# A hybrid decoder layer on eight cores: the sample tile's mixing, the attention scores and the embedding products at other places in the order

**Profile.** One profiled execution on the slowest core, in us unless ns is written; L12 is line 12 of the kernel. 1 busy time (PEld: TensorE's weight loads), 2 busy tenths in 40 slices (PEclk: granted clock), 3 DMA queues, 4 the chain that ended last, 5 costly groups with the idle time before them and its releaser, 6 DMA issues.

```text
span 1826.1 us, 26519 instructions; the slowest of 8 cores (1820.0 to 1826.1 us)
## 1 busy us (share of the span) xinstructions
PE 1774.4 (97%) x9940; PEld 942.1 (52%) x9940; DVE 788.1 (43%) x1215; ACT 505.4 (28%) x935; POOL 133.9 (7%) x139
## 2 busy tenths in 40 slices
PE   5999999999899999999999999999999999999997
PEld 3464545444444556555555555565656564644443
DVE  6555415825523511242424151515151515167886
ACT  6645335645611410000000000000000000006787
POOL 1002221222000000000000000000000000000000
PEclk9999999999999999999999999999999999999999
DMA  9951587176564272534344343525243433476332
GB/s 265 245 118 36 164 205 145 34 141 105 168 154 65 42 125 47 87 53 76 64 69 70 61 79 53 87 47 91 48 83 57 72 67 65 77 140 121 92 86 92
DMA packets 66772, 177.91 MB, mean 97 GB/s; under 512 B 27476, under 2 KB 28884, under 8 KB 62808
## 3 DMA queue, kind: packets, MB, share of 16 engines
q0 software_dynamic: 28960, 108.60, 36.0%
q1 hardware_dynamic: 37400, 67.10, 11.7%
q10 hardware_dynamic: 288, 0.52, 0.1%
HBM read 259.90 MB, written 18.87 MB: 153 GB/s over the span
## 4 chain that ended last, share of the span: by engine, by line
PE 93%; DMA 3%; DVE 1%; ACT 1%; issue 1%; SPq 1%; ACTq 0%; DVEq 0%; POOLq 0%
PE pf L282 90%; DMA arena<-xp 2%; PE pf L287 1%; DMA arena<-w_k 1%; SPq L2478 0%; PE pf L462 0%; PE pf L450 0%; PE pf L390 0%; PE pf L483 0%; DMA arena<-arena 0%; PE pf L342 0%; SPq L2425 0%; PE pf L520 0%; DVE arena L1641 0%; PE pf L484 0%
## 5 line engine op out<-in xcount | busy, mean ns | idle before, releaser
L282 PE MATMUL pf<-arena 128*128 128x512 bf16 (+2 forms) x8904 | 1698.0, 353 | 7.8 <-DVE arena L1911 2.3
L282 PEld LDWEIGHTS pf<-arena 128*128 128x128 bf16 x8904 | 867.3, 98 | 814.1 <-issue 28.1
L1828 DVE TENSOR_TENSOR arena<-pf,arena 128x384 bf16<-128x384 f32 x132 | 73.6, 558 | 606.9 <-PE pf L282 606.9
L1127 ACT ACTIVATE arena<-pf 128x384 bf16<-128x384 f32 x132 | 64.8, 491 | 894.5 <-PE pf L282 894.5
L1838 DVE TENSOR_TENSOR arena<-pf,arena 128x512 f32<-128x512 f32 x396 | 271.5, 691 | 64.5 <-DVE arena L1838 50.9
L2294 POOL DMA_DIRECT2D arena<-w_f x44 | 30.9, 702 | 679.1 <-PE pf L282 650.1
L287 PE MATMUL pf<-arena 128*128 128x128 bf16 x556 | 42.2, 230 | 19.6 <-DVE arena L1486 9.1
L287 PEld LDWEIGHTS pf<-arena 128*128 128x128 bf16 x556 | 36.8, 103 | 28.9 <-issue 23.1
L1486 DVE SCALAR_TENSOR_TENSOR arena<-arena 128x2048 bf16<-128x2048 f32 x17 | 39.9, 2349 | 17.0 <-ACT arena L869 16.9
L1798 DVE TENSOR_TENSOR arena<-pf,arena 128x512 f32<-128x512 f32 x36 | 24.4, 688 | 44.9 <-PE pf L282 44.9
L2337 POOL TENSOR_TENSOR arena<-arena 128x1024 f32<-128x1024 f32 x16 | 30.5, 1905 | 135.2 <-ACT arena L974 135.2
(11 more groups left out here) (169 smaller groups left out, 823.0 us busy)
## 6 DMA issues: line engine op xcount, KB each, us to landing
arena<-w_f POOLq DMA_DIRECT2D x44, 1024.0 KB, 12.9
arena<-w_f POOLq DMA_DIRECT2D x11, 2048.0 KB, 16.0
arena<-xm SPq DMA_DIRECT2D x18, 1024.0 KB, 10.5
arena<-w_tok POOLq DMA_DIRECT2D x8, 2048.0 KB, 24.3
arena<-xp SPq DMA_DIRECT2D x8, 1024.0 KB, 18.3
arena<-st SPq DMA_DIRECT2D x16, 512.0 KB, 5.2
sso<-arena SPq DMA_DIRECT2D x16, 512.0 KB, 2.9
arena<-w_out POOLq DMA_DIRECT2D x4, 2048.0 KB, 22.0
```

Source lines behind the costliest of these rows:

```text
L282: mm = nc.tensor.matmul(o, lhsT=lhs(k), rhs=rhs(k), start=k == 0, stop=k == nk - 1)
L1127: nc.scalar.activation(out=m.sg[q % 2][:, 0:n], in_=src[:, 0:n], func=AF.Silu).then_inc(s.act_sg.mark(u, c, gi, drains=("f1", u, c, gi, 0) ...
L1828: nc.vector.tensor_tensor(out=m.hT[fb % 2][:, j, t0 * 128:t1 * 128], in0=src[:, 0:n], in1=m.sg[q % 2][:, 0:n], op=ALU.mult).then_inc(s.dve ...
```

**Starting point.**

| | us |
|---|---|
| time, median of 3 runs | 1830.7 (1827.73 to 2183.74) |
| the profiled execution's own time | 1827.18 |
| its span, slowest core (core 5) | 1826.1 |
| spans of the eight cores | 1820.0 to 1826.1 |
| TensorE busy | 1774.4 (97%) |
| VectorE busy | 788.1 (43%) |
| ScalarE busy | 505.4 (28%) |
| granted clock, core 5 | 0.990 |

**Reference program.**

```python
a = rmsnorm(h, g_mix)
q, k, v, r, alow, u, vg = split_cols(a @ w_in, IN_SIZES)
# gated linear attention, chunk by chunk; S is the state
att = where(mask, (qb * exp(b - b_mid)) @ (kb * exp(b_mid - b)).T, 0)
o = (qb * exp(b)) @ S + att @ vb
o = rmsnorm(o, g_gla_norm) * silu(r)
# spatial gating inside chunks of 128 positions
vn = layernorm(gelu(vg), g_gmlp_ln, b_gmlp_ln)
m = rmsnorm(gelu(u) * (tril(w_s) @ vn + b_s), g_gmlp_out)
h = h + concatenate([o, m]) @ w_out
gate, up = split_cols(rmsnorm(h, g_ffn) @ w_ffn_in, (D_FF, D_FF))
h = h + (silu(gate) * up) @ w_ffn_out
pe = rmsnorm(p_l @ w_ple, g_ple)
h = h + pe * sigmoid(rmsnorm(h, g_ple_gate) @ w_ple_gate)
y = rmsnorm(h, g_final)
```

**Change tried.**

`attention(t)` now stands between the two gate products of every tile (before: for tile 0 alone). `mixing(8)` stands behind `o_proj(0, 0, 1)` and no longer ahead of it. The embedding products of tile 0 follow its first gate product. The embedding weights `wple` and the gain row `gpl` swap places in memory: `wple` is loaded once the second last feed-forward block has been multiplied, ahead of the third part of the gate weights, `gpl` once the last block has been. ScalarE squares the embedding of tile 0 behind its first sigmoid; VectorE norms it in one go, ahead of `g_norm(4)`. At the end `early_root`, which takes a square root of a number that nobody reads, goes ahead of the last two squares, and the second half of tile 7's `finish` goes behind the last mixing of tile 8.

```diff
@@ -209,10 +209,10 @@
     m.hT = [at(158, [128, 4, NTOK], BF16), at(137.53125, [128, 4, NTOK], BF16)]
     m.sg = [at(157, [128, 512], BF16), at(156, [128, 512], BF16)]
 
-    m.gpl = at(137.53125, [128, D], F32)
+    m.wple = at(137.53125, [128, 2, D], BF16)
     m.xg = [at(68, [128, D], BF16), at(145.53125, [128, D], BF16)]
     m.gpg = at(149.53125, [128, D], F32)
-    m.wple = at(159, [128, 2, D], BF16)
+    m.gpl = at(159, [128, D], F32)
     m.junk = at(158, [128, 512], BF16)
     m.sig = [at(72 + 2 * i, [128, 512], F32) for i in range(4)]
     m.gfin = at(80, [128, D], F32)
@@ -715,11 +715,8 @@
     ktok_tr("m1", 0)
     for t in range(8):
         gates_r(t, 0)
-        if t == 0:
-            attention(0)
+        attention(t)
         gates_r(t, 1)
-        if t > 0:
-            attention(t)
         state(t)
         if t == 1:
             ktok_tr("m1", 1)
@@ -738,9 +735,10 @@
         mixing(t - 1)
         if t >= 4:
             mn_tr(t - 4)
-    mixing(8)
     for t in range(8):
         o_proj(t, 0, 1)
+        if t == 0:
+            mixing(8)
         if t < 4:
             mn_tr(t + 5)
     o_proj(0, 2, 3)
@@ -777,8 +775,9 @@
     g_tr(1, 0)
     ffn_out(NFB - 1, 8, 0, 1, 2, 3)
     g_tr(1, 1)
-    gate(0, 0, 1, 3, 2)
+    gate(0, 0)
     embed(0, 0, 1, 2, 3)
+    gate(0, 1, 3, 2)
     gate(1, 0)
     embed(1, 0, 1)
     gate(1, 1)
@@ -1191,7 +1190,6 @@
 
     def early_root():
 
-        act.wait_ge(s.act_tail, s.act_tail.at("sq", 8, 2))
         act.wait_ge(s.dve_tail, s.dve_tail.at("pe", 8, 3))
         nc.scalar.activation(out=m.ps[0][:, 4:5], in_=m.ps[0][:, 4:5], func=AF.Sqrt, bias=EPS, scale=1.0).then_inc(
             s.act_tail.mark("table"), 1)
@@ -1366,11 +1364,11 @@
     for t in range(2, NT):
         g_root(t)
     sigmoid(0, 0)
+    p_square(0, 0, 1, 2, 3)
+    p_root(0)
     sigmoid(0, 1)
     sigmoid(0, 2)
     sigmoid(0, 3)
-    p_square(0, 0, 1, 2, 3)
-    p_root(0)
     p_square(1, 0, 1)
     h_square(0, 0)
     sigmoid(1, 0)
@@ -1452,8 +1450,8 @@
     h_square(8, 1)
     sigmoid(8, 2)
     sigmoid(8, 3)
+    early_root()
     h_square(8, 2, 3)
-    early_root()
     h_root(8)
     last_scale(GATE[0])
     last_scale(GATE[2])
@@ -1924,10 +1922,10 @@
         dve.wait_ge(s.act_tail, s.act_tail.at("hrt", t))
         nc.vector.reciprocal(out=m.fs[:, t, 5:6], in_=m.fs[:, t, 5:6]).then_inc(s.dve_tail.mark("rs", t), 1)
 
-    def finish(t):
+    def finish(t, *qs):
         dve.wait_ge(s.dve_tail, s.dve_tail.at("rs", t))
         dve.wait_ge(s.ld_gfin, s.ld_gfin.at())
-        for q in range(2):
+        for q in qs:
             hs = m.h[t][:, q * 1024:(q + 1) * 1024]
             nc.vector.scalar_tensor_tensor(out=hs, in0=hs, scalar=m.fs[:, t, 5:6], in1=m.gfin[:, q * 1024:(q + 1) * 1024],
                                            op0=ALU.mult, op1=ALU.mult).then_inc(s.dve_tail.mark("y", t, q), 1)
@@ -2143,15 +2141,12 @@
     g_norm(3)
     for t in range(4, NT):
         g_inverse(t)
+    p_sum(0)
+    p_norm(0, 0, 1, 2, 3)
+    mix(0, 0, 1)
     g_norm(4)
+    mix(0, 2, 3)
     g_norm(5)
-    p_sum(0)
-    p_norm(0, 0)
-    mix(0, 0)
-    p_norm(0, 1)
-    mix(0, 1)
-    p_norm(0, 2, 3)
-    mix(0, 2, 3)
     p_sum(1)
     g_norm(6)
     h_sum(0)
@@ -2159,12 +2154,12 @@
     p_norm(1, 0, 1, 2, 3)
     h_inverse(0)
     mix(1, 0, 1, 2, 3)
-    finish(0)
+    finish(0, 0, 1)
     h_sum(1)
     g_norm(8)
     p_sum(2)
     h_inverse(1)
-    finish(1)
+    finish(1, 0, 1)
     p_norm(2, 0, 1, 2, 3)
     mix(2, 0, 1, 2, 3)
     p_sum(3)
@@ -2172,14 +2167,14 @@
     p_norm(3, 0, 1, 2, 3)
     h_inverse(2)
     mix(3, 0, 1, 2, 3)
-    finish(2)
+    finish(2, 0, 1)
     p_sum(4)
     h_sum(3)
     p_norm(4, 0, 1, 2, 3)
     mix(4, 0)
     h_inverse(3)
     mix(4, 1, 2)
-    finish(3)
+    finish(3, 0, 1)
     p_sum(5)
     mix(4, 3)
     p_norm(5, 0, 1, 2, 3)
@@ -2188,11 +2183,15 @@
         h_sum(t - 1)
         mix(t, 1)
         h_inverse(t - 1)
-        finish(t - 1)
+        finish(t - 1, 0)
+        if t < 8:
+            finish(t - 1, 1)
         mix(t, 2)
         if t < 8:
             p_sum(t + 1)
         mix(t, 3)
+        if t == 8:
+            finish(7, 1)
         if t < 8:
             p_norm(t + 1, 0, 1, 2, 3)
     h_sum(8)
@@ -2325,7 +2324,7 @@
         load(1 + db, d.w_pg[db], "pg", db)
 
     def load_ple():
-        filled("f2", NFB - 1, 8, 3)
+        filled("f2", NFB - 2, 8, 3)
         nc.gpsimd.dma_start(out=m.wple, in_=d.w_ple.rearrange("a p n -> p a n")).then_inc(s.ld_wple.mark(by=16), 16)
 
 
@@ -2403,8 +2402,8 @@
     load_pg(0)
     load_pg(1)
     load_pg(3)
+    load_ple()
     load_pg(2)
-    load_ple()
     for t in range(2, NT):
         load_p(t)
     for n in range(3):
@@ -2550,9 +2549,8 @@
     residual(7)
     used(s.dve_hT, 2 * NFB - 1, 1, 2)
     row(m.gpg, d.g_pg, s.ld_gpg)
-    filled("f2", NFB - 2, 8, 3)
+    filled("f2", NFB - 1, 8, 3)
     row(m.gpl, d.g_ple, s.ld_gpl)
-    filled("f2", NFB - 1, 8, 3)
     row(m.gfin, d.g_fin, s.ld_gfin)
     for t in (2, 3, 4, 5, 6):
         turn(t, 0)
```

**Estimate beforehand.** TensorE, busy 97% of the span, was taken as the bound, so only its stops and slow stretches could go. Terms summed to 17 us on the slowest core, some 12 elsewhere; 15 off 1828 gave 1813 us, range 1806 to 1821.

**Outcome.** The kernel now needs 0.6% less time.

The changed kernel takes 1817.95 us, median of 4 runs (1816.83 to 1820.66), against 1829.4 us for the kernel before, run beside it; the ratio is 0.994, with a 95% interval of 0.9921 to 0.996. Single executions that ran slow as a whole, such as the 2183.74 us in the table of before (with it that median would be 1830.05 us), are left out of every median and ratio from here on. The profiled execution took 1818.12 us, with a span of 1817.1 us on its slowest core, core 6 (before: 1826.1 us, core 5). The change takes 0.6% off; the forecast was 1813 us.

A forecast was written before the change was run, and what follows sets the result against it.

The forecast's parts named there:

- the start of the last stage: Last stage: waits of 2.3 and 0.8 us and seven products at 2.70 against 1.55 us go; saves about 4.2 us.
- The mixing behind the first output products: Sample tile's mixing: two products of 7.07 us cover the cast wait; saves 5.21 + 1.01 + 2.63 = 8.9 us.
- strongest way to a slower kernel: Sigmoid behind 1.28 us table loads, late gains, delayed output bank returns: 18 us of waits and clock losses return, 1831 us.
- The slow matmuls behind a wait: Sample tile's mixing: clock fell during the wait, first 32 products take 9.70 us, next 32 take 7.07; 2.63 us.
- The scores between the gate products: Masked scores: five TensorE waits of 0.5 us end with a 3.5 us gate product between scores and use; saves 2.5 us.
- The feared wait of the fourth gate product: Last stage: the sigmoid freeing the fourth gate product's bank sits behind table loads of 1.28 us; part of the slower case.
- The end: Kernel end: the square-root table load of 1.28 us moves ahead of the last square; saves 1.3 us.
- the halved finish: Kernel end: gives little, since the last gate product sets that point; no size of its own.
- those that lost less clock: Cores other than the slowest: gain some 12 us, against a sum of 17 us on the slowest core.

**Why the direction and most terms were right, and the sum too large.**

The kernel became 11.5 us faster by the medians, from 1829.4 to 1817.95 us, where 1813 us was forecast within 1806 to 1821. The largest part of the gain is the start of the last stage: with it put back alone the kernel took 1821.6 us, 3.7 us more, and the traces of the slowest cores give 4.7 us there. The main cause of the shortfall is a new wait of 4.05 us in the output projection, with slower matmuls behind it: with VectorE's first two residual additions taken ahead of the sample tile's norm, that wait was gone and the kernel took 1811.48 us. The time lies in the forecast range because the range was 15 us wide; no term of the sum allowed for the new wait.

**The mixing behind the first output products: right in what it removes, wrong in what it leaves.** The forecast gave it 8.9 us: a wait of 5.21 us for the sample tile's cast, 1.01 us for a bank, and 2.63 us of slower matmuls behind them. All of that left its old place, and the two products now ahead of the mixing, 7.07 us together, do cover the cast. The step that failed is "Two products of 7.07 us now cover that wait; the mixing itself stays", by which all 8.9 us are saved: it followed the cast alone and did not count the banks again. Six banks go round, and a product may start only when its bank's former content has been read. The mixing's two banks came ahead of all output products before; now they come behind the first two, so the fifth output product, and no longer the seventh, is the first to take back a bank of an output product. That bank is freed by a residual addition, which stands in VectorE's program behind the norm of tile 8 (the sample tile). The norm needs ScalarE's square of tile 8, the square writes the buffer that the transposes of tile 6 read, and these stand right ahead of the fifth product. So TensorE waits for a chain that it has only just released itself: 4.05 us. The stretch around it, from the transposes of tile 4 to those of tile 7, takes 30.1 us instead of 32.1 on the slowest cores, a net 2.0 us (1.8 us in the mean of the eight cores); with the mixing alone put back in front it takes 31.5 to 32.4 us, and the kernel 1818.93 us. With the additions moved too, the stretch takes 23.0 us, 9.1 below the kernel before: the 8.9 us were there, and VectorE's order kept them.

The prediction named late bank returns of the output products as part of its strongest way to a slower kernel. That part came true, at about 7 us; the other parts (a sigmoid behind table loads, late gains) did not.

**The slow matmuls behind a wait: right, and the new wait has its own.** The prediction read from the trace that the clock fell during the wait, and counted 2.63 us for it. In the changed kernel the 32 matmuls behind the new wait take 9.91 us on the slowest core, and 8.61 to 9.91 us over the eight cores, against 7.07. On the slowest core, where the stop ends at 512.89 us, the granted clock is 1.00 up to 511 us, 0.50 from 512 to 518 and 1.00 again from 519 on; its mean of 0.71 over the 9.9 us accounts for the loss, (1 - 0.71) x 9.9 = 2.9 us against the 2.84 us between 9.91 and 7.07. The Trainium skill ("TensorE: Matmul & The Clock Gate", Part 1: The HAM clock gate) gives 1.2 GHz as the clock behind idleness and 2.4 GHz as the full one; the granted clock of 1.00 ahead of the wait and of 0.50 behind it agrees with these two levels. So the move exchanged one stop with a slow stretch for another stop with one.

**The scores between the gate products: right.** Forecast 2.5 us. The listed waits fell from 2.5 to 0.4 us, and the stretch that holds them from 197.8 to 194.9 us, so 2.9 us were saved. With the scores put back alone the stretch took 197.8 us again, on every core, and the kernel 1819.16 us.

**The start of the last stage: right.** Forecast 4.2 us, measured 4.7 us between the slowest cores of the two traces (3.8 us in the mean of the eight) and 3.7 us by putting it back. The feared wait of the fourth gate product for a sigmoid behind table loads came to 0.35 us: the first square-root table load was over at 1677.0 us, the sigmoid's at 1678.5, and the product started at 1679.37.

**The end: right.** Forecast 1.3 us; from the last sigmoid to the end it takes 9.70 us, 1.15 less. The table load of 1.28 us now runs while VectorE mixes the last piece, ahead of the last two squares and not behind them: from the start of the last square to that of the root behind it 2.20 us became 1.06. No run took the load and the halved finish apart. As the Trainium skill says of a switch between table sets ("ScalarE activation tables: per-element evaluation and per-set limits", What a function is on this engine), the load is the price of it, 1283 ns there and 1.28 us here, and functions of one set need none: the squares behind this load ran without another one.

**The sum.** Forecast terms 8.9 + 2.5 + 4.2 + 1.3 = 16.9 us. In the traces 2.0 + 2.9 + 4.7 + 1.15 = 10.8 us. The mixing's term alone fell short by 6.9 us, and the other three together came out 0.8 us larger than forecast. With the additions moved too the kernel took 1811.48 us, 16.6 us less than the kernel before beside it: then the whole sum was there. Its cores gained 13.8 to 17.5 us from the scores of tile 0 to the end, where the prediction had given those that lost less clock some 12.

**What to carry to other kernels.**

When a piece of work moves in an order that shares a ring of buffers, count the ring again behind it: every later taker meets an earlier owner. Then follow that owner's release through the order of the engine that frees it, and see whether anything ahead of it there waits for the engine that you want to free. Put the releases that others wait for ahead of work that only feeds something later; here two additions of 0.7 us each, moved ahead of one norm, were worth 6.7 us in the mean of the cores, over half of the 11.5 us of the whole change.

**What the runs showed of the hardware that was not expected.**

The slow stretch behind a stop was about as long behind a shorter stop. Behind the old stop of 5.21 us (and 1.0 us more, with 1.0 us of work between them) the next 31 or 32 matmuls took 8.47 to 9.82 us over the eight cores; behind the new stop of 4.05 us 32 matmuls took 8.61 to 9.91 us, and without a stop 7.07 us.

Where TensorE does not stop, cores and kernels agree to 0.02 us: the 1143.7 us from the transposes of tile 7 to the second transposes of tile 1 are the same on all eight cores of all six kernels, and so are the 23.0 us with the additions moved. The spread sits behind the stops (28.8 to 30.1 us for that stretch in the changed kernel, though all its cores waited 4.05 us) and in the kernel's start: the scores of tile 0 begin between 291.5 and 297.7 us. Against that spread a part worth 1 to 3 us is read from its own stretch on all cores and not from the time.
